# Pairs of attention steps that share a visit to half of the TensorE array

## What was changed

The values of two neighbouring M steps are issued back to back, in the turn in which the second one's came before; the first one's move one turn later. Where two D steps are neighbours, the score products of both are issued back to back in the first one's turn (six such pairs), and then the masks of the first and of the second.

```diff
+    heads = [i for i, s in enumerate(steps) if s[0] == "D"]
+    firsts = [i for i in heads if i + 1 in heads and (heads.index(i) == 0 or i - 1 not in heads)]
+
+    def values(i):
+
+        kinds = steps[i][0] + steps[i + 1][0] if i + 1 < len(steps) else ""
+        return [] if kinds == "MM" else [i - 1, i] if i and steps[i - 1][0] + steps[i][0] == "MM" else [i]
+
     for i, now in enumerate(steps):
-        jobs.append(("score", now))
+        if i in firsts:
+            jobs += [("rows", now), ("rows", steps[i + 1]), ("score", now), ("score", steps[i + 1])]
+        elif i - 1 not in firsts:
+            jobs.append(("score", now))
         between = fills.get(i, [])
...
-        if i >= 3:
-            s = steps[i - 3]
+        for n in values(i - 3) if i >= 3 else []:
+            s = steps[n]
             jobs.append(("value", s))
...
+            def diff_scores(s):
+
+                _, t, h = s
+                for j in range(t + 1):
+                    wait_drained(pe, ("dkT", j, h // 2))
+                wait_drained(pe, ("dqT", t, h // 2))
+                for i in range(2):
+                    r = slice(HD * i, HD * i + HD)
+                    mm(ps(("score", s))[:, i, 0:width(s)], dqT[t][r, h, :], dkT[r, h, 0:width(s)], True, False)
...
+                elif kind == "rows":
+                    wait_bank(pe, ("score", job[1]))
+                    diff_scores(job[1])
...
-                        for i in range(2):
-                            r = slice(HD * i, HD * i + HD)
-                            mm(o[:, i, 0:n], dqT[t][r, h, :], dkT[r, h, 0:n], True, False)
+                        if ("rows", s) not in schedule:
+                            diff_scores(s)
                         for i in range(2):
                             m = mm(o[:, i, n - P:n], identb[:, :], mask_chunk[:, :], False, True)
```

More of the change, by code:

```diff
@@ L1088, in _ @@
                     n = width(s)
-                    wait_bank(pe, job)
                     o = ps(job)
+                    if ("rows", s) not in schedule:
+                        wait_bank(pe, job)
                     if s[0] == "M":
```

## What the kernel has to compute

```python
def _mla_core(q_abs, q_rope, ckv, krope, qpos, kpos):
    s = einsum('bqhc,bkc->bhqk', q_abs, ckv) + einsum('bqhr,bkr->bhqk', q_rope, krope)
    s = where(_chunk_mask(qpos, kpos), s * (MLA_QK_DIM ** -0.5), NEG_INF)
    p = softmax(s, axis=-1)
    return einsum('bhqk,bkc->bqhc', p, ckv)        # then, per head, times w_uv

def _diff_core(q, k, v, qpos, kpos, lam):
    s = einsum('bqhid,bkhid->bhiqk', q, k) * (DIFF_HD ** -0.5)
    s = where(_chunk_mask(qpos, kpos), s, NEG_INF)
    p = softmax(s, axis=-1)
    a = p[:, :, 0] - lam * p[:, :, 1]
    return einsum('bhqk,bkhe->bqhe', a, v)
```

## Baseline

| | |
|---|---|
| median of 3 runs | 835.0 us |
| the profiled execution: its own time / its span | 834.43 us / 832.6 us |
| granted TensorE clock, share of full | 0.996 |
| TensorE products busy | 804.4 us (97%) |
| TensorE weight loads busy | 701.8 us (84%) |
| VectorE busy | 531.0 us (64%) |
| ScalarE busy | 409.0 us (49%) |
| chain that ended last: TensorE / issue / VectorE / ScalarE | 80% / 9% / 5% / 3% |

### Its profile

One profiled execution on the slowest core, in us unless ns is written; L12 is line 12 of the kernel. 1 busy time (PEld: TensorE's weight loads), 2 busy tenths in 40 slices (PEclk: granted clock), 3 DMA queues, 4 the chain that ended last, 5 costly groups with the idle time before them and its releaser, 6 DMA issues.

```text
span 832.6 us, 16906 instructions
## 1 busy us (share of the span) xinstructions
PE 804.4 (97%) x6588; PEld 701.8 (84%) x6588; DVE 531.0 (64%) x1055; ACT 409.0 (49%) x935; POOL 74.8 (9%) x102
## 2 busy tenths in 40 slices
PE   7999999999999999999999999999999999999994
PEld 5987788888889898778999988888888888887673
DVE  5566366556575657676922656676566776778877
ACT  4234533334444546442334656665567565687710
POOL 2120001000000000001210010001100100121002
PEclk9999999999999999999999999999999999999998
DMA  7731121211423343423232433334323343344203
GB/s 239 177 98 52 51 64 52 71 46 31 139 68 124 100 129 122 144 67 111 88 126 93 130 100 119 101 101 132 115 93 103 123 135 116 104 130 130 67 25 127
DMA packets 67533, 86.25 MB, mean 104 GB/s; under 512 B 6016, under 2 KB 53920, under 8 KB 67456
## 3 DMA queue, kind: packets, MB, share of 16 engines
q1 hardware_dynamic: 63712, 74.47, 29.0%
q0 software_dynamic: 3744, 10.70, 4.0%
HBM read 74.25 MB, written 10.90 MB: 102 GB/s over the span
## 4 chain that ended last, share of the span: by engine, by line
PE 80%; issue 9%; DVE 5%; ACT 3%; POOL 2%; DMA 1%; DVEq 0%; SPq 0%; POOLq 0%; ACTq 0%
PE turn L956 24%; PE pair L956 17%; PE proj L956 15%; PE value L956 15%; PE turn L1005 3%; PE turn L1181 2%; PE value L1005 1%; POOL rstd L929 1%; PE proj L1005 1%; DVE w_words L1615 1%; ACT w_words L1381 1%; PE proj L1181 1%; DVE probs L1734 1%; PE pair L1005 0%; DMA stage<-in_w_in_even_dram 0%
## 5 line engine op out<-in xcount | busy, mean ns | idle before, releaser
L1615 DVE TENSOR_TENSOR w_words<-stage,w_words 128x512 fp32r<-128x512 f32 (+1 forms) x136 | 91.8, 682 | 93.6 <-ACT w_words L1381 93.0
L956 PE MATMUL turn<-w_words,xT_hi 128*128 128x256 f32 (+2 forms) x680 | 144.4, 309 | 1.0 <-DVE xT_lo L1620 0.7
L956 PEld LDWEIGHTS turn<-w_words,xT_hi 128*128 128x128 f32 x680 | 109.3, 191 | 6.2 <-DVE x_sb L1866 1.5
L956 PE MATMUL turn<-w_words,xT_lo 128*128 128x256 f32 (+2 forms) x348 | 104.3, 300 | 0.0
L1381 ACT CAST w_words<-stage 128x512 fp32r<-128x512 f32 (+1 forms) x144 | 87.3, 616 | 28.9 <-DMA stage<-in_w_in_even_dram 14.7
L956 PE MATMUL proj<-w_words,xT_hi 128*128 128x256 f32 (+2 forms) x380 | 76.6, 300 | 0.3
L956 PE MATMUL value<-w_words,xT_hi 128*128 128x256 f32 (+2 forms) x348 | 75.1, 311 | 0.8 <-DVE w_words L1615 0.8
L956 PE MATMUL turn<-xT_hi,w_words 128*128 128x320 f32 x320 | 74.9, 314 | 0.0
L956 PE MATMUL pair<-w_words,xT_hi 128*128 128x512 f32 (+2 forms) x272 | 71.6, 350 | 0.1
L956 PEld LDWEIGHTS turn<-w_words,xT_lo 128*128 128x128 f32 x348 | 66.3, 191 | 2.5
L1457 ACT ACTIVATE work<-pair,peak 128x512 f32<-128x512 f32 (+4 forms) x80 | 40.9, 516 | 45.5 <-DVE peak L1723 45.4
(11 more groups left out here) (519 smaller groups left out, 1715.4 us busy)
## 6 DMA issues: line engine op xcount, KB each, us to landing
stage<-in_w_in_odd_dram SPq DMA_DIRECT2D x64, 256.0 KB, 2.7
stage<-in_w_in_even_dram SPq DMA_DIRECT2D x44, 256.0 KB, 2.8
k_c<-in_cache_sb_k_dram SPq DMA_DIRECT2D x32, 256.0 KB, 3.6
v_c<-in_cache_sb_v_dram SPq DMA_DIRECT2D x32, 256.0 KB, 3.0
mlaK<-in_cache_diff_k_dram SPq DMA_DIRECT2D x8, 512.0 KB, 3.9
mlaK<-in_cache_diff_v_dram SPq DMA_DIRECT2D x8, 512.0 KB, 4.3
stage<-in_w_out_even_dram SPq DMA_DIRECT2D x16, 256.0 KB, 2.6
stage<-in_w_out_odd_dram SPq DMA_DIRECT2D x16, 256.0 KB, 2.7
```

What stands on the lines that cost most here:

```text
L956: return nc.tensor.matmul(o, l, r, start=first, stop=last)
L1615: v.tensor_tensor(piece(w_lo[:, sec % 2, words]), piece(stage[:, n % STAGES, :]), piece(w_hi[:, sec % 2, words].bitcast(F32)), ALU.subtrac ...
```

## Forecast, written ahead of the run

The prediction took TensorE to bound the kernel: 8 x 0.24 + 5 x 0.30 - 0.5 = 2.9 us saved, so 835.0 - 2.9 = 832.1 us, 8 times in 10 between 829.8 and 834.4.

## Measured

The edit saved 0.87% of the run time.

The kernel after took 827.69 us (median of 4 runs, 826.86 to 827.74) against 835.01 us: a ratio of 0.9913, 95% interval 0.9899 to 0.9927, so 7.3 us less (6.1 to 8.4). That is two and a half times the forecast 2.9 us. The profiled execution took 827.74 us, its span is 826.0 us, and the granted TensorE clock is 0.996 as before.

A forecast was written before the change was run, and what follows sets the result against it.

The forecast's parts named there:

- It is busy almost without a gap through the first layer's attention: First layer's attention: TensorE bounds the kernel and has almost no gaps, while VectorE and ScalarE have slack; no size given.
- The price of a column-half visit: Latent prompt values: each of eight removed visits saves 0.24 us, 0.16 at the exit and an estimated 0.08 at entry.
- The price of a row-half visit: Differential scores: each removed visit saves 0.30 us, 0.22 fixed plus an estimated entry loss, counted for five pairs.
- the charge for the last pair: End of first layer's attention: TensorE waits for VectorE's chain behind the output projection, so this pair costs 0.5 us.
- The feared wait for the score banks: Differential pairs: TensorE waits about 0.8 us in each of six, giving 836.4 us; chance of slower by over 0.2%: 0.08.
- The later layer kept the gain: Second layer: TensorE bounds it too, so the 2.9 us saved should carry to the end.

## Review

### Why the prediction was wrong

The direction was right and the size was not: 2.9 us forecast, 7.3 us measured. The main cause of the measured outcome is the later place of the first latent value of each pair: it fills time in which TensorE had waited for VectorE's copies of the cached latents. That move alone, with all sixteen visits to the column halves of the array kept, gave 3.38 us, and the prediction had nothing for it. From the first latent scores to the second layer's first transposes the kernel after took 7.21 us less (290.55 against 297.76 us), and they part so:

- Moving the first value of each pair one turn later, with all sixteen visits kept, took 3.38 us from this stretch (whole time: ratio 0.9951).
- Merging these values on top of that took another 1.95 us (294.38 to 292.43 us; the kernel with the values merged alone took 829.62 us, against 835.67 us for the kernel before beside it).
- Merging the differential scores on top of that took another 1.88 us (292.43 to 290.55 us), and 1.44 us when done alone.

**The step that failed: "It is busy almost without a gap through the first layer's attention".** From this the prediction took it that only work taken from TensorE counts, and gave the later place of the first value no term at all. But TensorE did wait. The schedule goes in turns: the scores of one step, the values of an earlier one, transposes, and mostly a slice of a projection. The turn of a pair's second step often has no projection to fill it, and the scores of a sample step, which need the cached latents turned and copied, come right behind it. In four such places the scores started 0.65, 0.65, 0.45 and 0.45 us after the last transpose, where 0.11 us is the undisturbed distance: 1.76 us lost. In two more places a projection waited for the PSUM bank that holds the turned cache, until VectorE's copy had emptied it (the copy ended at 120.64 us and the projection began at 120.69 us): it started 0.40 us after the last transpose, where 0.03 us is undisturbed, 0.74 us lost in the two. In all 2.5 us. The moved value lengthens the column-half visit of just that turn by 0.66 or 0.87 us, out of a turn that has a projection to fill it, and all six distances fall to their undisturbed length; of the wait for the copies 0.15 us is left in the kernel after in each of two places, ahead of other transposes. The run that only let VectorE make these copies before a 0.69 us weight split, with TensorE's order untouched, took 3.0 us off the time (ratio 0.9964). That shows both the cause and the worth of the waits. Of the remaining 0.9 us of the move, 0.43 us is a single wait for VectorE ahead of the first values, which the later place also covers; the rest is spread over small distances, and its cause stays open.

How it was missed: products are pipelined and their modelled ends lie behind the next start, so a busy share of 97% does not exclude waits. The waits view listed 1.1 us of the products' idle time as "issue" and named no engine, where the distances between starts gave 1.76 us for the same four places. The two waits of the projection it did not list under the products at all; they stood in the weight loads' row of the page before, which names the copy with 0.7 us. The Trainium skill ("Perfetto Trace Analysis", Tensor Engine Instruction (MATMUL, LD_WEIGHTS)) says that the end of a product is estimated from its size and not observed. This trace agrees: of 0.54 us lost ahead of the scores at 171.19 us it shows 0.38 us as idle, since the last transpose is drawn 0.16 us past the moment when the scores could have begun.

**The price of a column-half visit was right.** This is what entering and leaving the layout of two 64-column halves costs. Forecast were 0.24 us, 0.16 at the exit and 0.08, an estimate, at the entry, so 8 x 0.24 = 1.9 us; merging the moved values gave 1.95 us. The starts bear out both parts. A visit of sixteen products and one of four took 1.03 and 0.37 us from the start to the next transpose, and one visit of twenty takes 1.24 us, 0.15 less. At the entry, the first product came 0.15 us after the last mask, where 0.06 us is usual when no visit follows: 0.09. The Trainium skill ("TensorEngine Tiling (Array Packing)", Key Properties) says that a change of tiling mode drains TensorE; the trace agrees, with 0.16 us past the last products of a sixteen-product visit before the next transpose begins.

**The price of a row-half visit was a little low, and the charge for the last pair too high.** For the layout of two 64-row halves, which the differential scores use, the forecast was 0.30 us for each of five pairs. The four undisturbed pairs in the middle saved 0.35, 0.37, 0.37 and 0.34 us, by the distance between the sample scores on either side of each. About 0.20 us of that lies in the products themselves (512 and 384 columns took 1.06 and 0.85 us apart, 1.71 us together), close to the forecast 0.22; the rest, at the entry and the masks, was more than the estimated 0.08. For the last pair the prediction charged 0.5 us of loss, since VectorE's chain behind the output projection sets the pace there. TensorE did wait longer (0.90 against 0.62 us of idle time), but from the sample scores ahead of that pair to the second layer's first transposes it took 51.35 us against 51.44 us. The mechanism held and the size did not: the pair gains almost nothing, and loses nothing. Together the differential scores gave 1.88 us where 1.0 was forecast.

**The feared wait for the score banks cost nothing.** The second step of a pair needs the PSUM slot of the step before the pair, and the prediction feared that TensorE would wait there about 0.8 us for that step's exponentials. One such wait stands in the trace after, at the first pair, on the second step's weight load:

```profile
216.32 0.36 PEld L967 LDWEIGHTS pair<-dkT,x_sb 64*128 64x128 f32 x4 [0.49 <-ACT work L1477]
```

Its products still start 0.43 us after those before them, like the others of this pair, so TensorE lost nothing. At the other five pairs no such wait is recorded.

**The later layer kept the gain, as forecast.** From its first transposes to the last product it took 429.52 us against 429.53 us.

### What to carry to other kernels

Before pricing a reordering, list the distances between starts on the busiest engine and look for places where the same pair of neighbours is sometimes farther apart; a busy share in the high nineties can hide some microseconds of such waits, and a block of work moved into that place can cover the wait beside what the move saves itself. Where the waited-for engine has slack, as VectorE here, moving one optional job behind the copy recovered most of the same time (2.82 of 3.38 us) without touching the busy engine's order. Whether it would add anything to the change itself was not run; there 0.3 us of such waits is left. A moved job has two terms, what it saves itself and what it does to the turn that it leaves and the turn that it enters; price both.

### What the runs showed of the hardware that was not expected

Merged alone, the differential scores gained 1.44 us, and on top of the merged values 1.88 us. Most of the difference is one place: with the scores merged alone, TensorE came 0.34 us too early to a pair of transposes of the rotated queries, in the turn after the one that issues the first merged pair, and waited for VectorE's rotation; when both are merged the later value fills that place. So the two halves of the change were not independent, though they touch different steps.
